# Second runs of an expert behind its first, down weights asked for by ScalarE, and all products of queries and cached keys on VectorE

## The chip, the cores and the metric

The kernel runs on one core of a Trainium2 chip. The metric is device time in microseconds. Three runs of the kernel before took 1522.13, 1525.04 and 1525.75 us, so the median is 1525.04 us.

In what follows PE is TensorE, DVE VectorE, ACT ScalarE, POOL GpSimd and SP SyncE. A name with a q behind it (SPq, ACTq, PEldq) is the sequencer of that engine, which issues DMAs, reads values into registers and branches.

## The reference

One layer of a decoder: 256 prompt rows and 8 rows of 8 sequences that are being decoded (264 tokens, width 1024, float32). Two parts matter here. The first is attention of each new token over 1024 cached keys and values, which lie in 8 pages of 128 rows:

```python
k_past = cache_k[page_table].reshape(DB, past, N_HEADS, HEAD_DIM)
s = jnp.einsum('bqhd,bkhd->bhqk', q, k_all).astype(jnp.float32) * scale + bias
```

The second is a mixture of 32 experts, of which each token takes the 4 with the largest router logits:

```python
top_logits, top_idx = lax.top_k(logits, TOP_K)
top_w = jax.nn.softmax(top_logits, axis=-1)
for e in range(N_EXPERTS):
    gu = x @ w_gate_up[e] + b_gate_up[e]
    gate = jnp.minimum(gu[:, :D_FF], SWIGLU_LIMIT)
    up = jnp.clip(gu[:, D_FF:], -SWIGLU_LIMIT, SWIGLU_LIMIT)
    act = (up + 1.0) * gate * jax.nn.sigmoid(SWIGLU_ALPHA * gate)
    out = out + combine[:, e:e + 1] * (act @ w_down[e] + b_down[e])
```

w_gate_up has 1024 x 2048 numbers for each expert (8 MB), w_down 1024 x 1024 (4 MB). In front of these stand the projections of the input (w_in, 28 MB), a convolution branch and the merging of both branches; behind them a layer norm.

## The kernel before

**The ring.** All large weights and the cache pages go through a ring of 12 places in SBUF, each 128 partitions x 8 KB, so 1 MB. In the expert loop places 0 to 7 take the eight chunks of an expert's gate and up weights (one row of 2048 numbers for a partition), places 8 to 11 (KT is 8) the four chunks of its down weights (two rows of 1024 numbers for a partition). `load_chunk` (line 344) asks for one chunk on SP's queue; 16 is added to `full[place]` when it has landed, and `loaded(place, i)` is the count that item i waits for. TensorE adds one to `weights_used` behind the last product of each chunk, and a place may be loaded again from then on.

**Items and steps.** An expert run on up to 64 of its rows (CAP) is an item. The first 32 items are the experts' first 64 rows in order of experts. Experts with more rows come again behind them, as extra items, so expert 31 is followed by the second run of the first expert that needs one, and its gate, up and down weights are loaded a second time. Item 0 runs inside the routing stage; then come `step(1)`, a loop of `step(i)` for i from 2 on (line 1007), `step(n_items - 1)` and a tail.

A step of TensorE (line 911) runs, in this order, the eight gate and up products of item i (`gate_up`, line 862; chunk c in place c), with small pieces of the neighbouring items between them (turning the selection columns behind chunk 1, scattering item i-2 into the output between chunks 2 to 4, gathering the rows of item i+1 behind 4, turning these behind 6), then the four down products of item i-1 (`down`, line 881) with the turning of item i's gate and up results behind the first of them. So the down weights are wanted once a step, in the last quarter of it. `gather` of the next item, the products of the step and the scatter all have VectorE and ScalarE work between them; ScalarE's last piece of a step is `copy_out` (line 1204), which waits for the last down product and copies the result out of PSUM. `copy_columns` at the start of the next step is ScalarE's next piece, and `scatter` waits for it.

**Who asks for weights.** SP alone, in one order: for each item eight gate and up chunks of the item, then four down chunks of the item before (`load_gate_up`, `load_down`, lines 352 and 357), each as soon as TensorE is done with what lies in its place. The down weights of the last item go to places 0 to 3 instead, which are free by then, and their products to another PSUM bank.

**The list.** VectorE counts each expert's rows beyond 64, 128, 192 and 256, makes a prefix sum and from it the pairs (expert, run) of the extra items; ScalarE stores them to DRAM and loads them back into the list, whose first 32 pairs GpSimd has written, and whose last entry is the number of extra items. From `items_ready` on every engine reads the number of items into a register (line 1240 on ScalarE), and VectorE each item's expert and run. SP reads the list only for the extra items.

**Keys of the cache.** For each of the 8 sequences 8 pages of keys pass through places 4 to 7, two to a place. Even pages are multiplied with the queries by VectorE (`key_scores`, line 1329), odd pages by GpSimd (`key_products`, line 471), and VectorE adds all products over the 64 numbers of a head (line 1317). SP loads the pages and, in the same queue, the columns of w_in for TensorE's projection (line 533) and the queries spread over 128 partitions (q_scratch).

Of the kernel before, what the change touches and what calls it, by code (L numbers as in the profile page):

```python
# [11 lines left out]
P = 128  # L12
# [7 lines left out]
POOL_PAGES = (1, 3, 5, 7)  # L20
# [3 lines left out]
extras_loaded extras_stored pool_consts x_turned x_copied params_turned params_copied smp_products  # L24
small_part small_copied smp_conv_mm logit_mm neg_abs softplus logf_done logf_stored proj_done proj_used q_turned q_copied
q_stored qb_free kv_turned kv_copied kv_stored prodP_full prodP_free scores_done self_done
# [6 lines left out]
acc_init extras_made items_ready b_turned b_copied pad_zeroed sel_ready selw_ready  # L33
# [6 lines left out]
def trunk_step(nc, x_prompt, x_sample, cache_k, cache_v, cache_logf, state_conv, page_table,  # L40
# [26 lines left out]
    extras_scratch = nc.dram_tensor("extras_scratch", [N_EXTRA + 2, 2], I32, kind="Internal").ap()  # L67
# [19 lines left out]
    with ExitStack() as ctx:  # L87
# [33 lines left out]
        items = sb("items", [1, LIST, 2], I32)  # L121
        extra_items = sb("extra_items", [P, 2], I32)
        n_extra_i = sb("n_extra_i", [1, 2], I32)
# [11 lines left out]
        prodP = [early[:, (3 + i) * D:(4 + i) * D] for i in range(2)]  # L135
# [50 lines left out]
        flags, prefix = rt[:, 641:769], rt[:, 769:897]  # L186
        eidx = rt[:, 897:903]
# [8 lines left out]
        weight_sum, shift_1 = v_cols[:, 1216:1248], v_cols[:, 1248:1280]  # L196
        y_rows_1 = [h_nat[:, 0, :], proj[:, 5 * CH:5 * CH + D], h_nat[:, 2, :]]
# [43 lines left out]
        def loaded(place, i):  # L241

            before = 16 * (SEC + 3) if place < 4 else 32 * (K_USES + V_USES) if place < 8 else 32 * V_USES
            return i * 16 + (before if place < 4 else before + 16)

        @block.sync
        def _(sp):
# [154 lines left out]
            def expert_of(i):  # L402
# [1437 lines left out]
```

## Time and profile before

| what | value |
|---|---|
| three runs | 1522.13, 1525.04, 1525.75 us; median 1525.04 us |
| profiled execution | 1525.17 us, of which the span 1523.4 us |
| PE busy | 1437.7 us (94%) |
| DVE busy | 630.0 us (41%) |
| ACT busy | 298.0 us (20%) |
| POOL busy | 93.1 us (6%) |
| bytes moved | 551.97 MB, mean 362 GB/s |
| share of queue q1 (SP) in 16 DMA engines | 91.6% |

The profile is one execution on the chip. Times count from the start of the span; the busy time of an engine is the time in which its instructions ran, without register work, branches and the issue of DMAs. Over the last two thirds of the span both TensorE and the DMA engines are close to full, at 415 to 419 GB/s in nearly every slice. The page's slices also carry the clock that TensorE was granted, as a share of its full 2.4 GHz; over the whole execution it was 0.983.

### The profile page before, as it was taken

To read this page: it belongs to the slowest core of one execution; us is meant where nothing else is said; L and a number is where in the kernel's file an instruction comes from. 1 tells how busy PE (TensorE), PEld (TensorE's weight loads), DVE (VectorE), ACT (ScalarE), POOL (GpSimd) and SP (SyncE) were. 2 spreads that over 40 slices of the span, in tenths; PEclk is the share of its full clock that TensorE was granted. 3 is DMA by queue.
4 is the path that set the end of the run, shared out by engine and by line. 5 is a ranking of instruction groups with operands and counts; after the bars stand their busy time and mean duration, and the time that the engine had idled before them with its cause. 6 is when DMAs were issued, how large, how long until landed. Compare 5 with 4: busy or idle time off the path is not lost.

```text
span 1523.4 us, 21891 instructions
## 1 busy us (share of the span) xinstructions
PE 1437.7 (94%) x6949; PEld 669.3 (44%) x6949; DVE 630.0 (41%) x1384; ACT 298.0 (20%) x746; POOL 93.1 (6%) x78
## 2 busy tenths in 40 slices
PE   8988899999999999999999999999999999999996
PEld 6766686445764333333333333333333333333332
DVE  0597979998234323332232323222322223232323
ACT  1202012445201121121121112112111211121111
POOL 2345520000000000000000000000000000000000
PEclk9999998899998999999999999999999999999998
DMA  9799995893932999999999999999999999999994
GB/s 286 233 355 379 369 302 233 335 383 110 353 111 111 342 387 417 417 418 418 417 418 418 418 416 418 419 418 416 419 418 417 416 419 419 416 417 419 418 415 183
DMA packets 152660, 551.97 MB, mean 362 GB/s; under 512 B 21734, under 2 KB 63263, under 8 KB 117788
## 3 DMA queue, kind: packets, MB, share of 16 engines
q1 hardware_dynamic: 151598, 549.09, 91.6%
q10 hardware_dynamic: 1022, 2.40, 0.4%
q8 instruction: 19, 0.31, 0.1%
q14 instruction: 21, 0.17, 0.0%
HBM read 548.00 MB, written 4.40 MB: 363 GB/s over the span
## 4 chain that ended last, share of the span: by engine, by line
PE 53%; DMA 18%; SPq 15%; DVE 6%; DVEq 4%; issue 2%; ACT 1%; POOL 1%; POOLq 0%; ACTq 0%
PE pb L870 19%; DMA ring<-in_w_gate_up 14%; SPq L344 14%; PE pb L533 9%; PE pb L889 7%; PE pb L819 4%; PE pb L853 3%; DVEq L1323 3%; DMA ring<-in_w_down 2%; PE pb L878 1%; PE pb L626 1%; DVE proj L1380 1%; DVEq L1289 1%; PE pb L725 1%; PE pb L843 1%
## 5 line engine op out<-in xcount | busy, mean ns | idle before, releaser
L870 PE MATMUL pb<-ring,v_nat 128*64 128x512 f32 x2176 | 516.4, 602 | 28.2 <-DMA ring<-in_w_gate_up 24.7
L870 PEld LDWEIGHTS pb<-ring,v_nat 128*64 128x64 f32 x2176 | 140.6, 137 | 308.2 <-issue 235.1
L889 PE MATMUL pb<-ring,proj 128*64 128x512 f32 x1088 | 252.3, 598 | 2.9 <-DMA ring<-in_w_down 1.5
L533 PE MATMUL pb<-xT,ring 128*128 128x264 f32 x1024 | 239.2, 396 | 15.5 <-DMA ring<-in_w_in 15.2
L533 PEld LDWEIGHTS pb<-xT,ring 128*128 128x128 f32 x1024 | 198.9, 195 | 54.3 <-issue 14.5
L1033 ACT COPY v_nat<-pb 128x512 f32<-128x512 f32 (+1 forms) x108 | 63.0, 586 | 624.3 <-PE pb L819 340.3
L889 PEld LDWEIGHTS pb<-ring,proj 128*64 128x64 f32 x1088 | 72.7, 136 | 151.8 <-issue 119.5
L1677 DVE TENSOR_TENSOR xT<-xT,pb 128x264 f32<-128x264 f32 x256 | 92.6, 424 | 95.1 <-PE pb L853 95.1
L1634 DVE COPY v_nat<-pb 128x512 f32<-128x512 f32 x34 | 23.5, 692 | 184.5 <-PE pb L870 184.5
L819 PE MATMUL pb<-proj,v_nat 128*64 128x512 f32 x408 | 94.7, 597 | 0.7 <-DVE v_nat L1570 0.7
L1625 DVE TENSOR_SCALAR lf<-asc 128x128 f32 (+1 forms) x102 | 28.8, 339 | 151.9 <-PE pb L860 151.9
L471 POOL TENSOR_TENSOR ring<-ring 128x1024 f32<-128x1024 f32 x32 | 82.0, 2566 | 93.0 <-DMA ring<-in_cache_k 36.6
L1183 ACT ACTIVATE v_nat<-pb,cpar 128x64 f32<-128x64 f32 x272 | 84.5, 425 | 1.2 <-PE pb L843 1.2
L1644 DVE TENSOR_TENSOR proj<-pb,asc 128x256 f32<-128x256 f32 x136 | 48.2, 417 | 76.0 <-PE pb L878 76.0
L853 PE MATMUL pb<-lf,v_nat 64*128 64x264 f32 x512 | 74.3, 409 | 0.0
L853 PEld LDWEIGHTS pb<-lf,v_nat 64*128 64x128 f32 x512 | 44.1, 186 | 55.6 <-DVE xT L1677 26.0
L1629 DVE TENSOR_SCALAR v_nat<-asc 128x64 f32 (+3 forms) x102 | 19.3, 246 | 118.7 <-PE pb L819 117.8
L1033 ACT COPY proj<-pb 128x264 f32 (+4 forms) x58 | 22.8, 400 | 191.4 <-PE pb L533 168.2
L1317 DVE TENSOR_REDUCE S_smp<-ring 128x1024 f32 x48 | 58.2, 1212 | 3.2 <-issue 3.2
L1380 DVE SCALAR_TENSOR_TENSOR proj<-proj,cw 128x255 f32<-128x255 f32 (+14 forms) x120 | 56.1, 471 | 2.1
L1657 DVE TENSOR_TENSOR proj<-proj 128x512 f32<-128x512 f32 x34 | 23.5, 692 | 77.6 <-PE pb L889 77.5
L819 PEld LDWEIGHTS pb<-proj,v_nat 128*64 128x64 f32 x408 | 29.1, 138 | 58.3 <-issue 56.7
(294 smaller groups left out, 969.7 us busy)
## 6 DMA issues: line engine op xcount, KB each, us to landing
ring<-in_w_gate_up SPq DMA_DIRECT2D x272, 1024.0 KB, 20.1
ring<-in_w_down SPq DMA_DIRECT2D x136, 1024.0 KB, 23.9
ring<-in_cache_k SPq DMA_DIRECT2D x64, 512.0 KB, 6.1
ring<-in_cache_v SPq DMA_DIRECT2D x64, 512.0 KB, 7.0
ring<-in_w_in SPq DMA_DIRECT2D x28, 1024.0 KB, 8.6
ring<-q_scratch SPq DMA_DIRECT2D x8, 512.0 KB, 8.2
ring<-in_w_attn_proj SPq DMA_DIRECT2D x4, 1024.0 KB, 10.6
ring<-in_w_out SPq DMA_DIRECT2D x4, 1024.0 KB, 12.4
```

The lines of the kernel that those rows point to most:

```text
L344: sp.dma_start(ring[:, place, :].rearrange("p (t n) -> p t n", t=2), src).then_inc(full[place], 16)
L471: nc.gpsimd.tensor_tensor(prodP[j % 2], ring[:, 4 + g // 2, (g % 2) * D:(g % 2 + 1) * D], qb[par], ALU.mult).then_inc(sem["prodP_full"], 1)
L533: last = mm(pb[m % 2][:, 0:TOK], w[:, k, (m % 2) * P:(m % 2 + 1) * P], src[:, k, :], start=(k == 0), stop=(k == KT - 1))
L819: last = mm(pb[3][half * CAP:(half + 1) * CAP, :], sel[:, t, :], y_rows_1[t][:, half * 512:(half + 1) * 512], start=t == 2, stop=t == 1)
L853: last = mm(pb[b][:, 0:TOK], out_sb[r, q * P:(q + 1) * P], selT[r, :], start=True, stop=True)
L870: last = mm(pb[b][half * CAP:(half + 1) * CAP, :], lhs, ring[:, place, c0:c0 + 512], start=c == 0, stop=c == KT - 1)
L889: last = mm(pb[b][half * CAP:(half + 1) * CAP, :], act_buf[:, 2 * k + t, :], ring[:, place + k, c0:c0 + 512], start=k == 0 and t == 0, sto ...
L1033: return nc.scalar.copy(out, in_)
L1183: last = nc.scalar.activation(xg[:, j, half * CAP:(half + 1) * CAP], bank(4, 4)[:, j, half * CAP:(half + 1) * CAP], ACT.Identity, bias=b_c ...
L1317: return v.tensor_reduce(S_smp[:, g, bass.ds(s * H, H)], prod.rearrange("p (h d) -> p h d", h=H), X, ALU.add)
L1380: stt(acc, proj[:, bass.ds(u0, SEQ - d)], w_d, acc, ALU.mult, ALU.add)
L1677: tt(accT[:, k, :], accT[:, k, :], pb[b][:, 0:TOK], ALU.add)\
```

## The change

**Second runs.** The list is now in order of experts: the second run of an expert stands directly behind its first. Each item has an expert, a run and the number of the visit (an expert's first item begins a visit, the further ones belong to it). Gate and up weights are loaded once a visit and stay in places 0 to 7 for all of its items. Expert 0's further runs are the exception: they stay at the end of the list as a visit of their own. SP loads the gate and up chunks of expert e as `first_item(e)`, the item with which its visit begins, allows, so it reads this number from the list for each expert. TensorE reads the number of the visit in each step (`visit_of`) for the counts that it waits for.

**Down weights.** SP no longer asks for them, but for those of item 0. ScalarE asks for all four chunks of an item behind `copy_out`, when all four places are free (`load_down`), so it needs no further wait; it reads the item's expert from the list first. The last item's down weights go to places 8 to 11 like all others.

**The list.** VectorE makes prefix sums of the further runs and by comparisons three columns (expert, run, visit) with one item on each partition. TensorE turns them into rows (three products with the identity, within item 0), and VectorE copies these into the list. The store to DRAM and the load back are gone, as is GpSimd's initial list.

**Keys.** GpSimd's products are gone. VectorE makes both products of a place one behind the other, sets the place free behind the second, and then adds both.

```diff
+        def first_item(engine, visit_no):
+            return engine.value_load(items[0:1, 3, bass.ds(visit_no, 1)], min_val=0, max_val=E + N_EXTRA) + 1
+        def last_item(engine):
+            return engine.value_load(items[0:1, 3, LIST - 2:LIST - 1], min_val=0, max_val=N_EXTRA) + E
 # SP
-            def load_down(e, place, i):
-                for k in range(4):
-                    sp.wait_ge(sem["weights_used"], (i - 1) * PLACES + (place + k + 1))
-                    load_chunk(dn_v[bass.ds(e, 1), k, :, :, :].rearrange("o p t n -> (o p) t n"), place + k)
...
+            sp.wait_ge(sem["items_ready"], 1)
             with sp.Fori(2, E) as e:
-                load_gate_up(e, e)
-                load_down(e - 1, KT, e)
-            sp.wait_ge(sem["items_ready"], 1)
-            n_extra = sp.value_load(items[0:1, LIST - 1, 0:1], min_val=0, max_val=N_EXTRA)
-            n_items = n_extra + E
...
-            with sp.If(n_extra):
-                with sp.Fori(E, n_items) as i:
-                    load_gate_up(expert_of(i), i)
-                    load_down(expert_of(i - 1), KT, i)
-            load_down(expert_of(n_items - 1), 0, n_items)
+                load_gate_up(e, first_item(sp, e))
+            n_again = sp.value_load(items[0:1, 3, LIST - 1:LIST], min_val=0, max_val=4)
+            with sp.If(n_again):
+                n = first_item(sp, E)
+                load_gate_up(0, n)
 # GpSimd
-            with pool.Fori(0, NS // 2) as i:
-                for par in range(2):
-                    key_products(i * 2 + par, par, i)
 # TensorE
-            def gate_up(i, c, place):
-                pe.wait_ge(full[place], loaded(place, i))
+            def gate_up(visit_no, c, place):
+                pe.wait_ge(full[place], loaded(place, visit_no))
-            def down(i, place, chunks, b=2):
+            def down(i, loads, chunks, b=2):
+                place = KT
                 pe.wait_ge(sem["act_ready"], i)
                 for k in chunks:
-                    pe.wait_ge(full[place + k], loaded(place + k, i))
+                    pe.wait_ge(full[place + k], loaded(place + k, loads))
+            def visit_of(i):
+                return pe.value_load(items[0:1, 2, bass.ds(i, 1)], min_val=0, max_val=E)
             def step(i, first=False, last=False):
+                now = 1 if first else visit_of(i)
...
+                if c == 2:
+                    pe.wait_ge(sem["list_made"], 1)
+                    pe.wait_ge(sem["yT_copied"], 6)
+                    for r in range(3):
+                        last = mm(pb[7][0:1, r * LIST:(r + 1) * LIST], list_cols[0:LIST, r:r + 1],
+                                  ident[0:LIST, 0:LIST], start=True, stop=True)
+                    last.then_inc(sem["list_mm"], 1)
 # ScalarE
+            def load_down(i):
+                e = act.value_load(items[0:1, 0, bass.ds(i, 1)], min_val=0, max_val=E - 1)
+                for k in range(4):
+                    act.dma_start(ring[:, KT + k, :].rearrange("p (t n) -> p t n", t=2),
+                                  dn_v[bass.ds(e, 1), k, :, :, :].rearrange("o p t n -> (o p) t n"))\
+                        .then_inc(full[KT + k], 16)
-            act.wait_ge(sem["extras_made"], 1)
-            act.dma_start(extras_scratch, extra_items[0:N_EXTRA + 2, :]).then_inc(sem["extras_stored"], 16)
-            act.dma_start(items[0:1, LIST - 1, :], n_extra_i[:, :]).then_inc(sem["extras_loaded"], 16)
...
+            act.wait_ge(sem["items_ready"], 1)
             with act.Fori(2, n_items - 1) as i:
...
                 copy_out(i, PLACES - 1)
+                load_down(i)
 # VectorE
             def key_scores(s, par, n_par):
                 dve.wait_ge(qb_full[par], n_par * 16 + 16)
                 for r in range(4):
                     dve.wait_ge(full[4 + r], s * 32 + 32)
-                    tt(prodD[r % 2], ring[:, 4 + r, 0:D], qb[par], ALU.mult)
-                    if r:
-                        pool_page(s, r - 1)
-                    else:
-                        fence()
-                    add_products(s, 2 * r, prodD[r % 2])
-                pool_page(s, 3)
+                    prods = prodD[r % 2], prodE[r % 2]
+                    for j in range(2):
+                        tt(prods[j], ring[:, 4 + r, j * D:(j + 1) * D], qb[par], ALU.mult)
+                    dve.drain().then_inc(free[4 + r], 1)
+                    for j in range(2):
+                        add_products(s, 2 * r + j, prods[j])
 # VectorE, the list
+            v.tensor_reduce(more[:, 0:E], flags.rearrange("p c e -> p e c"), X, ALU.add)
...
+            v.tensor_tensor_scan(ends, more, more, 0.0, ALU.add, ALU.bypass)
...
+            ts(begun, ends, kidx, None, ALU.is_le)
...
+            stt(list_cols[:, 0:1], again, -float(E), visit, ALU.mult, ALU.add)
+            stt(list_cols[:, 1:2], again, kidx, first, ALU.add, ALU.subtract)
+            v.tensor_copy(list_cols[:, 2:3], visit)
+            dve.drain().then_inc(sem["list_made"], 1)
...
+            dve.wait_ge(sem["list_mm"], 1)
+            v.tensor_copy(items[0:1, 0:3, :].rearrange("o a n -> o (a n)"), pb[7][0:1, 0:3 * LIST])
+            dve.drain().then_inc(sem["items_ready"], 1)
```

## Rows read from the trace of the kernel before

The columns of a timeline are the start and the length in microseconds, engine, line, operation, what is written and read, the count, and in brackets the idle time ahead of it with what ended it. Those of a stretch are its length, the busy time of PE, PEld, DVE, ACT and POOL with the instructions that ended in it, the granted clock, the DMA share and GB/s.

**Rows 1.** The page's part 6: DMA issues, KB, us to landing.

```profile
ring<-in_w_gate_up SPq DMA_DIRECT2D x272, 1024.0 KB, 20.1
ring<-in_w_down SPq DMA_DIRECT2D x136, 1024.0 KB, 23.9
```

**Rows 2.** Busy time by stretch: engines in order, clock, DMA share, GB/s.

```profile
600.00:685.50 85.50, 85.50 (x423) 31.16 (x421) 26.36 (x72) 16.00 (x40) 0.00 (x0) 1.00 1.02 418
862.00:952.30 90.30, 86.86 (x419) 30.03 (x417) 25.69 (x69) 15.45 (x39) 0.00 (x0) 1.00 1.02 418
```

**Rows 3.** Timeline of PE, 598 to 632 and 920 to 985.

```profile
603.18 3.60 PE L870 MATMUL pb<-ring,v_nat 128*64 128x512 f32 x16
...
631.43 1.03 PE L870 MATMUL pb<-ring,v_nat 128*64 128x512 f32 x4
...
921.75 1.94 PE L870 MATMUL pb<-ring,v_nat 128*64 128x512 f32 x8 [0.56 <-DMA ring<-in_w_gate_up]
...
951.83 1.94 PE L870 MATMUL pb<-ring,v_nat 128*64 128x512 f32 x8 [0.55 <-DMA ring<-in_w_gate_up]
```

**Rows 4.** Timeline of SP's queue, 600 to 665 and 925 to 985.

```profile
653.71 6.70 SPq L344 DMA_DIRECT2D ring<-in_w_down  x4
...
945.06 16.35 SPq L344 DMA_DIRECT2D ring<-in_w_down  x4
```

**Rows 5.** DMA queues, 907 to 909: packets, MB, share of 16 engines.

```profile
q1 hardware_dynamic: 199, 0.80, 99.5%
```

**Rows 6.** Timeline of ACT, 600 to 635.

```profile
603.39 0.59 ACT L1033 COPY v_nat<-pb 128x512 f32<-128x512 f32 x1 [2.59 <-PE pb L889]
607.35 0.38 ACT L1033 COPY lf<-pb 128x264 f32<-128x264 f32 x1 [3.37 <-PE pb L860]
```

**Rows 7.** Lines 1240 and 1007: ns min/median/max, first and last start.

```profile
L1240 ACTq TENSOR_LOAD <-items x1: 494/494/494, 508.2 to 508.2; - x1
...
L1007 PEldq COMPARE_BRANCH  x31: 76/208/213, 570.8 to 1461.5; - x31
```

**Rows 8.** DMA queues, 119 to 124, then 124 to 126.

```profile
q10 hardware_dynamic: 313, 1.15, 56.2%
q1 hardware_dynamic: 582, 0.86, 47.1%
...
q10 hardware_dynamic: 177, 0.63, 77.7%
q1 hardware_dynamic: 202, 0.19, 27.2%
```

**Rows 9.** Line 344, a lone request at 419.1.

```profile
DMA to landing us min/median/max: 4.9/4.9/4.9
```

**Rows 10.** Timeline of PE, and busy time of two stretches.

```profile
159.77 7.38 PE L533 MATMUL pb<-xT,ring 128*128 128x264 f32 x32 [2.42 <-DMA ring<-in_w_in]
...
178.44 51.79 PE L533 MATMUL pb<-xT,ring 128*128 128x264 f32 x224 [2.72 <-DMA ring<-in_w_in]
...
160.00:163.00 3.00, 3.00 (x15) 2.54 (x15) 2.65 (x3) 0.00 (x0) 0.57 (x1) 1.00 1.04 378
179.00:182.40 3.40, 3.40 (x9) 2.65 (x8) 3.17 (x4) 0.00 (x0) 0.42 (x1) 0.50 1.04 368
```

**Rows 11.** Timelines of PE and ACT at the tail.

```profile
1494.31 1.94 PE L889 MATMUL pb<-ring,proj 128*64 128x512 f32 x8 [0.87 <-DVE proj L1657]
...
1493.48 0.59 ACT L1033 COPY v_nat<-pb 128x512 f32<-128x512 f32 x1 [3.94 <-PE pb L889]
```

**Rows 12.** Lines 1329 and 1317, and waits (us, times, longest).

```profile
L1329 DVE TENSOR_TENSOR ring<-ring x16: 1224/2230/3314, 56.3 to 202.6; 128x1024 f32<-128x1024 f32 x16
...
L1317 DVE TENSOR_REDUCE S_smp<-ring x48: 1204/1210/1222, 57.7 to 214.3; 128x1024 f32 x48
...
PE pb L533 <- DMA ring<-in_w_in: 15.2, 8, 3.4
...
DVE lf_after L1359 <- DMA asc<-out: 6.7, 1, 6.7
```

More of the change, by code:

```diff
@@ L134, in trunk_step @@
         prodD = [early[:, 2 * D:3 * D], asc[:, 0:D]]
-        prodP = [early[:, (3 + i) * D:(4 + i) * D] for i in range(2)]
+        prodE = [early[:, (3 + i) * D:(4 + i) * D] for i in range(2)]
         x_nat = early[:, 5 * D:8 * D].rearrange("p (t d) -> p t d", d=D)
@@ L185, in trunk_step @@
         counts = rt[:, 609:641]
-        flags, prefix = rt[:, 641:769], rt[:, 769:897]
-        eidx = rt[:, 897:903]
+        flags = rt[:, 641:769].rearrange("p (c e) -> p c e", e=E)
+        more, ends, begun = rt[:, 769:802], rt[:, 802:835], rt[:, 835:868]
+        visit, expert, first, again, chunk = (rt[:, 868 + i:869 + i] for i in range(5))
+        list_cols = rt[:, 880:883]
         iota_f = asc[:, 904:1288]
@@ L918, in step @@
                     pe.wait_ge(sem["xg_ready"], i * KT + KT)
-                gate_up(i, 1, 1)
+                gate_up(now, 1, 1)
                 if first:
@@ L931, in step @@
                     turn_columns(i - 2)
-                    gate_up(i, 2, 2)
+                    gate_up(now, 2, 2)
                     pe.wait_ge(sem["selT_copied"], i - 1)
@@ L943, in step @@
                     gather(i + 1)
-                gate_up(i, 5, 5)
-                gate_up(i, 6, 6)
+                gate_up(now, 5, 5)
+                gate_up(now, 6, 6)
                 if not last:
                     turn_tokens(i + 1)
-                gate_up(i, 7, 7)
-                down(i, KT, range(0, 1))
+                gate_up(now, 7, 7)
+                down(i, i, range(0, 1))
                 turn_gate_up(i + 1)
-                down(i, KT, range(1, 4))
+                down(i, i, range(1, 4))
             def turn_last_tile():
@@ L1009, in _ @@
             step(n_items - 1, last=True)
-            down(n_items, 0, range(0, 1), 1)
+            loads = n_items
+            down(n_items, loads, range(0, 1), 1)
             turn_sums(1)
             turn_columns(n_items - 2)
-            down(n_items, 0, range(1, 2), 1)
+            down(n_items, loads, range(1, 2), 1)
             scatter_rows(n_items - 2, False)
             turn_columns(n_items - 1)
-            down(n_items, 0, range(2, 4), 1)
+            down(n_items, loads, range(2, 4), 1)
             scatter_rows(n_items - 1, True)
@@ L1682, in _ @@
             for c in range(4):
-                ts(flags[:, c * E:(c + 1) * E], counts, float(CAP * (c + 1)), None, ALU.is_gt)
+                ts(flags[:, c, :], counts, float(CAP * (c + 1)), None, ALU.is_gt)
             fence()
-            v.tensor_tensor_scan(prefix, flags, flags, 0.0, ALU.add, ALU.bypass)
+            v.tensor_reduce(more[:, 0:E], flags.rearrange("p c e -> p e c"), X, ALU.add)
             fence()
+            ts(more[:, E:E + 1], more[:, 0:1], -1.0, None, ALU.add)
+            fence()
@@ new lines, in _ @@
+            v.memset(more[:, 0:1], 0.0)
+            fence()
+            v.tensor_tensor_scan(ends, more, more, 0.0, ALU.add, ALU.bypass)
+            fence()
+            stt(ends, ends, float(1 - SLOT0), iota_f[:, 0:E + 1], ALU.add, ALU.add)
+            fence()
+            ts(begun, ends, kidx, None, ALU.is_le)
+            fence()
+            v.tensor_reduce(visit, begun, X, ALU.add)
+            tt(begun, begun, ends, ALU.mult)
+            fence()
+            v.tensor_reduce(first, begun, X, ALU.max)
@@ L1702, in _ @@
-            ts(extra_items[:, 1:2], eidx[:, 1:2], 1.0, None, ALU.add)
-            v.tensor_copy(n_extra_i[:, 0:1], prefix[0:1, 127:128])
-            v.memset(n_extra_i[:, 1:2].bitcast(F32), 0.0)
-            dve.drain().then_inc(sem["extras_made"], 1)
+            ts(items[0:1, 3, 1:E + 2], ends[0:1, :], -1.0, None, ALU.add)
+            ts(items[0:1, 3, LIST - 2:LIST - 1], ends[0:1, E:E + 1], -float(E), None, ALU.add)
+            ts(items[0:1, 3, LIST - 1:LIST], more[0:1, E:E + 1], 1.0, None, ALU.add)
```

74 lines of the change are left out of this document (19 added, 55 removed).

## The prediction

> **What bounds the kernel now.** I read the page first, for where the time lies. Its slices and its chain of waits give two parts: some 540 us of projections, attention and routing, then the expert loop, one item a step, with TensorE and the weight transfers side by side all the way. The page's DMA issues tell the loop's size: 272 transfers for gate and up are 34 items of eight, so two experts have a second run [rows 1]. With the inputs of the reference these are experts 15 (83 rows) and 30 (85); neither is expert 0, which alone would be loaded again.
>
> Then the stretches of the loop. Early TensorE never idles, later it does, and the DMA engines carry the same 418 GB/s in both [rows 2]. The timeline of TensorE gives the two step lengths: 603.18 to 631.43 is 28.25 us, the floor of TensorE; 921.75 to 951.83 is 30.08 us with a wait for the first chunks [rows 3]. The first nine steps run at 28.25, those from 801 us on at 30.12 (median): twelve chunks of 1 MB at the DMA engines' pace. The two differ by 1.87 us; nine steps of that (16.8 us) are the lead that the weights had and lost. So in the later loop the transfers are the bound, with TensorE 1.87 us behind them. The 32 steps that end before the tail reach from 546.67 to 1493.4, 946.8 us.
>
> Last, the queue of SP. Issuing four down chunks takes 6.70 us early, mostly waiting for TensorE, and 16.35 us later, because the queue is then full [rows 4].
>
> **The change part by part.**
>
> Second runs behind the first. Sixteen chunks are not loaded. The pace of gate and up comes from two rows: a packet of the down weights (4 KB) takes 0.160 us of an engine (199 packets, 99.5% of 16 engines for 2 us) [rows 5], so the 64 packets that an engine moves for four down chunks take 10.2 us; the remaining 19.9 us of a 30.12 us step go to 64 packets of 8 KB, 0.311 us each. Sixteen chunks are 39.8 us of transfers. They can't all be won: TensorE has 28.25 us of work in each of 34 items whatever is loaded.
>
> Down weights asked for by ScalarE. Before, each down chunk was asked for by SP as its place came free, in one queue with gate and up, so they went in the order of use. Now ScalarE asks for all four after `copy_out`, when the last down product of the step is done. Times from the start T of the next step: the copy starts at T+0.2, and the next work of ScalarE is at T+4.2 [rows 6]. A value read on ScalarE takes 0.49 us [rows 7], some 0.4 us of register work follows, and four issues at 0.34 to 0.38 us (6.70 us less the waits) with their moves take 2 us: they end near T+3.2, so ScalarE itself has room and that costs nothing. If its queue were full as SP's is, an issue would take 4.1 us (16.35/4), `copy_columns` would be 13 us late, and TensorE, which wants it for `scatter`, would stall; at most four requests lie in ScalarE's queue, half of the twelve that fill SP's, so I take nothing.
>
> What matters is how two queues share the DMA engines. The nearest rows: at 119 to 126 us ScalarE's stores of k and v ran beside a full queue of SP. From 124 to 126, when SP's was blocked in an issue and both had work, 177 packets came from ScalarE's queue and 202 from SP's, though ScalarE's were four times as large: 77.7% against 27.2% of the engines' time. From 119 to 124 it was 313 against 582 [rows 8]. So turns go by packets, one for one or a little worse for ScalarE, not by bytes. In the loop SP's packets are the large ones: with one for one, a down packet waits for one of gate and up, 0.160 + 0.311 = 0.471 us for a pair.
>
> Worked through a step: a lone request lands 4.9 us after its issue [rows 9], of which 2.5 us are its own packets, so about 1.9 us pass before the first packet and 0.5 after the last. ScalarE's first request is out at T+1.2, its packets start at T+3.1. SP's first place is free at T+2, packets at T+4, and from there a chunk is asked for every 2.7 us while it now takes eight pairs (3.8 us), so SP's queue stays full. The down queue is alone for 0.9 us (6 of 64 packets of each engine); the other 58 take 58 x 0.471 = 27.3 us. The fourth chunk has landed at T+31.8. TensorE wants it at T+28.25-1.72 = T+26.5, so a wait of 5.3 us appears at the end of each such step, while gate and up of the next item lie ready.
>
> That wait has a second price. After an idle time of 2.72 us at 178.44 the granted clock was 0.50 for the next 3.4 us; after 2.42 us at 159.77 it stayed at 1.00 [rows 10]. At 1.2 in place of 2.4 GHz the fourth product takes 3.44 in place of 1.72 us. The step becomes 31.8 + 3.4 = 35.2 us, 33.5 if the clock holds. If ScalarE's turns are worse than one for one, the four end with the rest: T+3.1 + 30.1 + 0.5 = T+33.7, a step of 37.1 us. If they are better, down to an equal share of time, the wait is gone (first rival).
>
> The steps: 15, 31 and 33 load no gate and up beside the down chunks and stay at 28.25 us; the other 29 of the 32 are 35.2. 29 x 35.2 + 3 x 28.25 = 1105.5 us, 158.7 more than 946.8.
>
> The tail. The last down chunks were in flight ahead of their use: their first product began 0.9 us after the copy [rows 11]. Now they are asked for at T+1.2 and the first lands 4.9 us later, T+6.1; the other three follow within the work that was there before. Plus 5.5 us (4 to 8).
>
> TensorE reads the visit's number once a step. Nearest row: 0.49 us on ScalarE; the loop's branches on TensorE's sequencer come at 570.8 (first) and 1461.5 (last), 4.1 and 2.4 us ahead of the step's first product [rows 7]. It is covered: 0; without that cover 32 x 0.7 = 22 us.
>
> The list itself. Two small DMA round trips go, some ten short vector operations and three products of 64 columns come, the latter on TensorE while the clock is low: plus 0.5 us (0 to 3). TensorE did not wait for the list before.
>
> Key products. GpSimd's 32 are gone, VectorE makes 32 more. Its own products take 1.22 us at the least and 2.2 us in the median, the additions 1.21 us throughout: the long ones are those that ran beside GpSimd [rows 12]. Without GpSimd 64 products and 64 additions take 64 x 2.43 = 155.5 us, and now they span 159 us (56.3 to 215.5): no gain and no loss of VectorE's pace. Pages come free 2 to 4.5 us earlier in a sample, as both products precede the additions, which lets SP ask earlier for the columns of w_in behind them; TensorE waits 15.2 us for these in all, and VectorE waits 6.7 us for a row that SP sends after them [rows 12]. The second number caps the gain. I take -2 us (-6.7 to +4).
>
> **Sum**, against the profiled execution's 1525.17 us (span 1523.4 and 1.8 around it; the median of the three runs is 1525.04): 1525.2 + 158.7 + 5.5 + 0.5 - 2 = 1688 us.
>
> **The rivals.**
>
> Equal shares. If the queues shared the engines' time equally, the four down chunks would land by T+24.5 and never be waited for; gate and up would take 5 us a chunk meanwhile. TensorE would then begin to wait with four chunks of lead left, not with none: five steps at 28.25 in place of nine (+7 us). Step 16 and about three after it, and 31 to 33, come down to 28.25: 7 x 1.87 = -13 us. With tail, list and keys -2: 1523.5, no change. For it: ScalarE's 56.2% of the time from 119 to 124. Against it: 124 to 126. The Trainium skill's page "DMA: Bandwidth & Descriptors", section "Queues, rings and completion order", has the engines go round the queues by packets of typically 9 to 17 descriptors; were such a packet one request's part on an engine (8 of 8 KB or 16 of 4 KB), the shares would be equal and this rival true. The stretch 124 to 126 speaks against that: SP's request there had 64 packets of 1 KB on an engine and ScalarE's 8, and the counts were about even.
>
> Faster. Chunks arrive in the order of use as before, and the lead won in step 16 lasts nine steps: 13 x 1.87 = -24.3, with the rest 1505 us. It needs down chunks that land early without delaying gate and up; nothing in the rows gives that.
>
> The clock holds through the waits: 33.5 us a step, 29 x 33.5 + 84.8 - 946.8 = +109.5, 1639 us. It is a bound of the forecast, as 37.1 us a step is (1743).
>
> **How the numbers follow.** Forecast (a step of 33.5 to 37.1) 0.62; equal shares 0.22, spread by its small terms over 1510 to 1540, of it 0.09 faster, 0.08 the same, 0.05 slower; faster 0.08; something between 1540 and 1636 0.08. A measurement tells 0.3% (4.6 us) from no change. Faster 0.17, same 0.08, slower 0.75. The range 1515 to 1730 takes in most of the forecast and of the equal shares; the likeliest case's own is 1636 to 1743.
>
> **What would show it.** Right: steps of 33 to 37 us from the first on; TensorE waiting for the down chunks late in a step and not for gate and up; the down chunks landing 7.5 us apart (16 pairs of packets), the first near T+9, the fourth near T+32; SP no longer blocked; mean rate of the loop down to about 360 GB/s; granted clock below 1 in each step; steps 15 and 31 near 28 us. Wrong: down chunks landing within 24 us of T, or steps of at most 30.2 us.

## The result, and the profile after

The changed kernel takes 1579.82 us (median of four runs, 1579.32 to 1580.68) where the kernel before takes 1525.22: a ratio of 1.0363, 95% interval 1.0345 to 1.0381, so 54.6 us slower. The direction was forecast, the size was not: 162.8 us had been forecast. The profiled execution has a span of 1578.9 us, 55.5 more than before.

Where these lie follows from three moments in both traces. The first product of step 2 starts at 546.29 (546.67 before): -0.4 us. From there to the last `copy_out` of the loop, at 1542.43 (1493.48 before), the 32 steps take 996.1 us in place of 946.8: +49.3. From there to the end it is 36.5 us in place of 29.9: +6.6.

The page's DMA issues, to be held against [rows 1]: 16 chunks of gate and up are gone, 132 down chunks are asked for by ScalarE, and both land sooner after their request than before, as no request waits in a full queue any longer.

```profile
ring<-in_w_gate_up SPq DMA_DIRECT2D x256, 1024.0 KB, 12.4
ring<-in_w_down ACTq DMA_DIRECT2D x132, 1024.0 KB, 15.4
```

Yet TensorE waits for the down chunks. The waits of the whole span (total us, times, longest; the columns in w_in and VectorE's row as in [rows 12]):

```profile
PE pb L865 <- DMA ring<-in_w_down: 67.4, 18, 5.8
...
PE pb L508 <- DMA ring<-in_w_in: 12.6, 7, 2.9
...
DVE lf_after L1344 <- DMA asc<-out: 4.4, 1, 4.4
```

No line of gate and up is among them. The timeline of TensorE shows the place, two steps that answer to [rows 3], and one row of the tail:

```profile
864.26 4.11 PE L845 MATMUL pb<-ring,v_nat 128*64 128x512 f32 x16
...
893.01 3.60 PE L845 MATMUL pb<-ring,v_nat 128*64 128x512 f32 x16
...
925.29 3.68 PE L865 MATMUL pb<-ring,proj 128*64 128x512 f32 x8 [5.28 <-DMA ring<-in_w_down]
928.76 1.71 PE L845 MATMUL pb<-ring,v_nat 128*64 128x512 f32 x4
```

```profile
1548.14 3.51 PE L865 MATMUL pb<-ring,proj 128*64 128x512 f32 x8 [5.76 <-DMA ring<-in_w_down]
```

The step from 864.26 has no wait and lasts 28.75 us. The one from 893.01 waits 5.28 us for its fourth down chunk, whose product then takes 3.68 us, and lasts 35.75. In the tail the first down product waits 5.76 us where it waited 0.87 [rows 11]. The busy time by stretch (columns as in [rows 2]) gives these two steps, and step 15, the first run of expert 15, whose gate and up weights stay for the second run:

```profile
864.26:893.01 28.75, 28.75 (x141) 10.46 (x139) 8.56 (x23) 5.15 (x13) 0.00 (x0) 0.98 0.94 387
893.01:928.76 35.75, 30.39 (x142) 10.50 (x140) 8.56 (x23) 5.15 (x13) 0.00 (x0) 0.92 0.97 400
957.68:985.93 28.25, 28.25 (x142) 10.29 (x139) 8.56 (x23) 5.15 (x13) 0.00 (x0) 1.00 0.51 206
```

In the long step 30.39 of 35.75 us are products; at the full clock they are 28.25. So 5.4 us of it are the wait and 2.1 the granted clock of 0.92. Step 15, in which no gate and up are loaded, takes 28.25 us at half the DMA share.

The steps of the whole loop alternate. Of the 32, 13 are long (31.9 to 35.9 us, 34.6 in the mean; each second one, but around the second runs), 18 lie between 28.2 and 29.7 (28.9 in the mean), and the last one, which lacks a gather, is 26.3. That is 13 x 34.6 + 18 x 28.9 + 26.3 = 996 us.

Why one step is short and the next long is in the landings. Times from the start T of a step, from the timelines and the landings of single requests:

```
step from   gate/up of step before    down chunks land      length
            last landed               first      fourth
864.26      T+1.3                     T+6.4      T+26.8     28.75
893.01      T+5.4                     T+10.4     T+32.2     35.75
928.76      (none)                    T+6.3      T+26.0     28.93
985.93      (none)                    T+5.9      T+26.8     28.61
1014.53     T+4.9                     T+9.8      T+31.5     34.93
```

In the table, a step that begins with empty or nearly empty DMA engines has its fourth chunk in time, at T+26 to T+27. It then lasts only some 28.7 us, while gate and up of the next item need until T+33.5 to T+34.1, so the next step begins with some 5 us of them left. Its down packets begin later, the fourth chunk lands near T+32, and it lasts 35 us, long enough for everything to land.

How the sharing goes can be counted. The DMA queues in two stretches (packets, MB, share of 16 engines, as in [rows 8]), first the beginning of the short step, then the middle of the long one:

```profile
q10 hardware_dynamic: 389, 1.53, 100.9%
```

```profile
q1 hardware_dynamic: 569, 4.14, 66.2%
q10 hardware_dynamic: 563, 2.18, 36.2%
```

With both at work 569 packets of SP's queue stand against 563 of ScalarE's (505 and 531 without the small ones of under 512 bytes): about one for one, and 66.2% of the time against 36.2%. And in the short step ScalarE's queue is alone until 870.8, for 373 packets (389 less 16 small ones), 23 of an engine's 64, though SP's first request was out at 866.8. That request landed late by itself:

```profile
L348 SPq DMA_DIRECT2D ring<-in_w_gate_up x1: 342/342/342, 866.8 to 866.8; - x1
...
DMA to landing us min/median/max: 8.6/8.6/8.6
```

8.6 us, where a lone one took 4.9 [rows 9]. In the long step it is ScalarE's queue that begins late. Its first request is out at 894.00; from 894 to 897 SP's queue, with what is left of gate and up, has the engines to itself:

```profile
q1 hardware_dynamic: 168, 1.25, 99.7%
```

The first down packets follow at 897.0, T+4.0, as SP's last are moving. SP's next packets come at T+5.5, and by then 9 of an engine's 64 down packets have gone.

ScalarE's side is as it was worked out: the copy at T+0.26, four issues in 2.08 us, free again at T+3.1, and `copy_columns` not late [rows 6].

```profile
864.52 0.59 ACT L1021 COPY v_nat<-pb 128x512 f32<-128x512 f32 x1 [7.47 <-PE pb L865]
865.28 2.08 ACTq L1217 DMA_DIRECT2D ring<-in_w_down  x4
868.93 0.38 ACT L1021 COPY lf<-pb 128x264 f32<-128x264 f32 x1 [3.83 <-PE pb L835]
```

VectorE's key products, the last answer to [rows 12], all have the length of the short ones of before:

```profile
L1317 DVE TENSOR_TENSOR ring<-ring 128x1024 f32<-128x1024 f32 x48 | 57.2, 1218 | 9.4 <-DMA ring<-q_scratch 5.7 <-issue 3.7
```

### The profile page after: what moved, and what is told of

It is laid out like the page before. It is cut to its first block, busy times and chain, and to the rows that moved or that the text cites. A ratio compares the mean times of both kernels' runs of the same rounds, so it can differ in the third digit from the quotient of the medians.

```text
span 1578.9 us, 22035 instructions
## 1 busy us (share of the span) xinstructions
PE 1455.3 (92%) x6955; PEld 680.9 (43%) x6956; DVE 637.6 (40%) x1421; ACT 298.1 (19%) x747; POOL 10.6 (1%) x44
## 4 chain that ended last, share of the span: by engine, by line
PE 49%; DMA 33%; DVE 8%; DVEq 5%; ACTq 2%; issue 2%; ACT 1%; SPq 0%
DMA ring<-in_w_down 32%; PE pb L845 15%; PE pb L865 11%; PE pb L508 8%; PE pb L794 3%; DVEq L1318 3%; PE pb L828 2%; DVE ring L1317 2%; ACTq L1217 2%; DVE proj L1365 1%; DVEq L1281 1%; PE pb L853 1%; PE pb L601 1%; PE pb L700 1%; DVE proj L1371 1%
## 5 line engine op out<-in xcount | busy, mean ns | idle before, releaser
L865 PE MATMUL pb<-ring,proj 128*64 128x512 f32 x1088 | 273.4, 641 | 67.8 <-DMA ring<-in_w_down 67.4
L845 PEld LDWEIGHTS pb<-ring,v_nat 128*64 128x64 f32 x2176 | 147.6, 140 | 279.0 <-issue 275.9
L865 PEld LDWEIGHTS pb<-ring,proj 128*64 128x64 f32 x1088 | 76.4, 143 | 223.3 <-issue 132.8
L1612 DVE TENSOR_SCALAR v_nat<-asc 128x64 f32 (+3 forms) x102 | 19.3, 246 | 118.8 <-PE pb L794 117.8
L1317 DVE TENSOR_TENSOR ring<-ring 128x1024 f32<-128x1024 f32 x48 | 57.2, 1218 | 9.4 <-DMA ring<-q_scratch 5.7
```

Source lines behind the costliest of these rows:

```text
L845: last = mm(pb[b][half * CAP:(half + 1) * CAP, :], lhs, ring[:, place, c0:c0 + 512], start=c == 0, stop=c == KT - 1)
L865: last = mm(pb[b][half * CAP:(half + 1) * CAP, :], act_buf[:, 2 * k + t, :], ring[:, place + k, c0:c0 + 512], start=k == 0 and t == 0, sto ...
L1317: tt(prods[j], ring[:, 4 + r, j * D:(j + 1) * D], qb[par], ALU.mult)
```

## The experiments

Each kernel below is an edit of the changed kernel, but for the last, which is one of the kernel before. Ratios are against the kernel before, with 95% intervals. Four kernels ask whether the shared engines are the cause and in what way, one what the second runs bring, one whether the alternation is understood, and one prices the keys.

**Gate and up in packets of 4 KB** (`gu_4k`).

```diff
                 for c in range(KT):
                     sp.wait_ge(sem["weights_used"], (i - 1) * PLACES + (c + 1))
-                    load_chunk(gate_up(e, c), c)
+                    for t in range(2):
+                        sp.dma_start(ring[:, c, t * D:(t + 1) * D],
+                                     gu_v[bass.ds(e, 1), c, :, t * D:(t + 1) * D].rearrange("o p n -> (o p) n"))\
+                            .then_inc(full[c], 16)
```

The counts in `loaded` are doubled for places 0 to 7.

> The changed kernel, with each chunk of gate and up weights asked for by SP in two requests of 128 rows of 4 KB, so that its packets are as large as those of the down weights. Theory A (the DMA engines take packets of the two queues in turn, one for one, so 8 KB against 4 KB leaves the down weights a third of the time): the down weights now get half of the time, four chunks need 64 pairs of 2 x 0.160 us = 20.5 us, the fourth lands by T+25 in every step (T is the start of the step), TensorE doesn't wait for it, and the time falls to 1505 to 1530 us. Theory B (ScalarE's queue gets a third of the bytes whatever the packets are, or its requests are slow by themselves): the fourth chunk still lands near T+32 in every second step, 1580 us. That SP issues 16 requests for eight costs it 2.7 us a step, which it has.

1543.14 us, 1.0128 (1.0111 to 1.0145). Queues from 760 to 775, two steps, and the waits:

```profile
q10 hardware_dynamic: 817, 3.15, 52.7%
q1 hardware_dynamic: 823, 3.00, 50.1%
```

```profile
752.22:780.46 28.24, 28.24 (x141) 10.28 (x139) 8.56 (x23) 5.13 (x13) 0.00 (x0) 1.00 1.03 409
780.46:813.50 33.04, 30.24 (x142) 10.58 (x140) 8.56 (x23) 5.14 (x13) 0.00 (x0) 0.95 1.03 410
```

```profile
PE pb L851 <- DMA ring<-in_w_gate_up: 36.0, 17, 2.8
...
PE pb L871 <- DMA ring<-in_w_down: 5.8, 1, 5.8
```

Again one for one, 817 to 823, but with packets of one size that is half of the time for each. The fourth chunk lands by T+25.4 in every step of the loop, and the only wait for a down chunk left is that of the tail. Theory A holds for the mechanism, and theory B falls. The time missed its range all the same, for a reason that the expectation left out: now gate and up are late, 36.0 us in 17 waits of up to 2.8 us, at which the clock falls (0.95). Packets of 4 KB also move a little less: 409 and 410 GB/s in these steps against 418 [rows 2], 0.6 us in a step of 30.

**Gate and up held back** (`gu_held`, then `gu_held2`).

```diff
             def load_gate_up(e, i):
+                sp.wait_ge(full[KT + 2], loaded(KT + 2, i - 1))
                 for c in range(KT):
```

In `gu_held` the count was `loaded(KT + 2, i - 2)`, which is the down weights of one step earlier.

> The changed kernel, with SP's requests for gate and up held back until the third of the four down chunks asked for at the start of the same step has landed; nothing else is changed, and no transfer is dropped. Theory A (a long step comes from gate and up packets that take turns with the down packets; gate and up chunks have 10 us and more to spare): the down chunks land by T+25 in all steps, the steps of 35 us go, all are 28.25 to 30.2 us, 1500 to 1520 us. Theory B (the down weights are late because ScalarE asks for them late, some 28 us ahead of their use, whatever else is in flight; holding gate and up back then makes these late too): steps of 33 us or more remain or new waits for gate and up appear, 1580 us or more.

1578.32 us, 1.0345 (1.0321 to 1.037), with the same long and short steps as the changed kernel. The wait never held anything, so this says nothing on either theory; it is the changed kernel once more, and shows how well its time repeats.

> As gu_held, with the count mended: SP's gate and up requests for an item now wait until the third of the four down chunks that were asked for at the start of this very step has landed (in gu_held they waited for those of the step before, which had always landed, so that nothing was held). Theory A (a step is long when gate and up packets left over from the step before take turns with the down packets from their start on): held back, gate and up start near T+11, down chunks land by T+26 in all steps, no wait for the fourth is longer than 1 us, no step is longer than 30.5 us, 1500 to 1525 us. Theory B (the down weights are late because they are asked for late, whatever else moves): steps of 33 us and more stay, 1570 us or more.

1532.34 us, 1.0041 (1.0025 to 1.0057). The waits, and a step from late in the first half of the loop:

```profile
PE pb L846 <- DMA ring<-in_w_gate_up: 41.1, 38, 1.5
...
PE pb L866 <- DMA ring<-in_w_down: 5.8, 1, 5.8
```

```profile
900.66:931.31 30.65, 28.54 (x142) 10.20 (x140) 8.56 (x23) 5.15 (x13) 0.00 (x0) 1.00 1.01 410
```

No transfer was dropped and none was asked for earlier, and the long steps are gone: the down chunks land by T+26 everywhere, the one wait left is in the tail. So asking 25 us ahead of the use is early enough, and what made the chunks late is what moved beside them. The expectation missed in two points: single steps reach 31.8 us, and the sum is 7 us above its range, since gate and up now come just in time or late (41.1 us in 38 waits, short ones, the clock stays at 1.00).

**Each down chunk asked for as its place comes free** (`down_early`).

```diff
                 gathered(i + 1)
+                load_down(i, e, range(1))
                 sigmoid(i + 1)
+                load_down(i, e, range(1, 4))
                 copy_out(i, PLACES - 1)
-                load_down(i)
```

`load_down` now waits for the place of each chunk; the expert is read before.

> The changed kernel, with ScalarE asking for each down chunk as soon as its own place is free: the first before the sigmoid of the step, the other three behind it and ahead of copy_out, in place of all four behind copy_out. Theory A: the first request goes out some 5 us, the last some 1.5 us earlier; the down packets start 4 to 5 us earlier and still take turns with those of gate and up, so the fourth lands at T+27 or so where it was T+31.8; the long steps shrink from 35.2 us to 28.5 to 30.5, and the time comes to 1505 to 1535 us. Theory B (the wait of the long steps is not set by when the requests go out): 1570 to 1580 us. copy_out comes 0.4 us later, which is wanted only 10 us on: no cost.

1507.9 us, 0.9891 (0.9874 to 0.9908). Waits, and two stretches (three steps of the first kind, one of the later):

```profile
PE pb L845 <- DMA ring<-in_w_gate_up: 15.8, 18, 1.4
PE pb L865 <- DMA ring<-in_w_down: 8.0, 15, 0.8
```

```profile
688.05:775.44 87.39, 85.40 (x420) 30.61 (x418) 25.69 (x69) 15.73 (x39) 0.00 (x0) 1.00 1.02 418
894.36:924.51 30.15, 28.54 (x141) 10.21 (x139) 8.57 (x23) 5.25 (x13) 0.00 (x0) 1.00 1.02 418
```

Theory A. The same two queues share the engines in the same way, and the kernel is 72 us faster than the changed one, because the requests go out earlier (T-7.0 to T+0.3 in a step, in place of T+1.0 to T+2.6): 8.0 us of waits for down chunks in place of 67.4, none over 0.8, and the clock stays at 1.00. The loop becomes what it was before the change, one bound by the transfers (418 GB/s), with fewer of them.

**Down weights asked for by SP again** (`down_on_sp`). ScalarE's `load_down` is taken out, and SP runs over the items:

```diff
+            with sp.Fori(2, n_items) as i:
+                with sp.If(entry(2, i, E) - entry(2, i - 1, E)):
+                    load_gate_up(entry(0, i, E - 1), i)
+                load_down(i - 1)
+            load_down(n_items - 1)
```

`entry` reads the list; `load_down` waits for each place, as before the change.

> The changed kernel, with the down weights asked for by SP again, in the order of use (gate and up of an item, then the down weights of the item before), the second runs still behind the first with their gate and up weights loaded once; the last item's down weights go to places 8 to 11 as in the changed kernel. Theory A (the whole loss comes from the second queue): no step has a wait for down weights of 3 us or more, the steps after each second run are 28.25 us and the others 30.1, and the time is that of the faster rival of the prediction, 1505 us (1500 to 1512). Theory B (part of the loss comes from the new order of items or from TensorE reading the number of the visit): 1520 us or more.

1499.21 us, 0.9837 (0.9821 to 0.9854).

```profile
PE pb L854 <- DMA ring<-in_w_gate_up: 9.9, 18, 0.6
```

```profile
1006.40:1034.66 28.26, 28.26 (x142) 10.29 (x139) 8.57 (x23) 5.14 (x13) 0.00 (x0) 1.00 1.02 418
1292.10:1352.37 60.27, 57.95 (x279) 20.05 (x279) 17.15 (x47) 10.29 (x27) 0.00 (x0) 1.00 1.02 418
```

Theory A, and the fastest kernel of the study: all of the change but the second queue. 9.9 us of waits for gate and up, none of them over 0.6 us, none for down chunks. From the second run of expert 15 on ten steps in a row are at TensorE's 28.25 us, since SP ran ahead while it had nothing to load for that run; then come steps of 30.1, two of them in the second row. The prediction's faster rival had 1505 with a tail of +5.5 us in it; with SP asking for the last down chunks as their places come free there is none of that.

**Second runs loaded again** (`reload`).

```diff
-            with sp.Fori(2, E) as e:
-                load_gate_up(e, first_item(sp, e))
...
+            with sp.Fori(2, n_items) as i:
+                load_gate_up(sp.value_load(items[0:1, 0, bass.ds(i, 1)], min_val=0, max_val=E - 1), i)
...
-                now = 1 if first else visit_of(i)
+                now = i
```

> The changed kernel, with the gate and up weights of a second run loaded again in its new place behind the first run, 16 chunks more; TensorE counts by items. Theory A (the changed loop is bound by the down chunks' way through shared DMA engines, in a pair of steps of 28.8 and 35 us, so bytes of gate and up hardly matter): the two steps of 28.25 us become ordinary ones, 32 us in the mean, and the time rises by 7 us to 1587 (1580 to 1595). Theory B (the loop is bound by bytes): 16 chunks of 2.49 us, 1615 us or more.

1582.08 us, 1.0375 (1.0354 to 1.0396). The 16 chunks that are worth some 20 us in `down_on_sp` are worth next to nothing here: the interval overlaps that of the changed kernel. Theory A: the two steps in question became long ones, 33.3 and 34.6 us, and from the first product of step 2 to that of the last step it is 974.1 us in place of 969.8. That is 4.3 us of the 7 it gave; in this execution the loop also began 4.5 us earlier, at 541.82. The wait for down chunks is much the same as without the 16 chunks:

```profile
PE pb L862 <- DMA ring<-in_w_down: 71.3, 21, 5.9
```

**Down requests behind SP's first** (`down_later`). This asks whether the alternation is understood.

```diff
                 copy_out(i, PLACES - 1)
+                act.wait_ge(sem["weights_used"], (i + 1) * PLACES + 1)
                 load_down(i)
```

> The changed kernel, with ScalarE's four requests of a step sent behind TensorE's first gate and up product of the next step, some 2 us later, so that SP's first request goes out ahead of them. Theory A (what made every second step short is that the down packets had the engines to themselves for 19 to 27 of the 64 packets of an engine, where the prediction had counted 6): now none are alone in any step, all 64 pairs of 0.453 us follow from T+5 or so, the fourth chunk lands near T+34 in every step that loads gate and up, all of these are alike at 36 to 39 us, and the time is 1720 to 1800 us, beyond the forecast of 1688. Theory B (short and long steps alternate whatever the first few packets do; the requests merely come 2 us later): 13 long steps longer by 2 us each, the short ones up to 31 us, 1600 to 1660 us.

1748.25 us, 1.1463 (1.1444 to 1.1482). A step, with its row of busy time, ScalarE's requests and their landings:

```profile
912.12:949.83 37.71, 30.98 (x142) 10.67 (x140) 8.57 (x23) 5.15 (x13) 0.00 (x0) 0.91 0.81 334
```

```profile
912.12 4.19 PE L845 MATMUL pb<-ring,v_nat 128*64 128x512 f32 x16
...
939.13 1.94 PE L865 MATMUL pb<-ring,proj 128*64 128x512 f32 x8 [1.43 <-DMA ring<-in_w_down]
946.36 3.68 PE L865 MATMUL pb<-ring,proj 128*64 128x512 f32 x8 [5.29 <-DMA ring<-in_w_down]
949.83 1.07 PE L845 MATMUL pb<-ring,v_nat 128*64 128x512 f32 x2
```

```profile
915.39 2.32 ACTq L1217 DMA_DIRECT2D ring<-in_w_down  x4
```

```profile
DMA to landing us min/median/max: 9.3/19.3/29.0
```

Theory A. The requests come 2 us later, and the kernel loses 168 us to the changed one. The third and the fourth chunk are waited for in every step that loads gate and up, the steps but the first are alike (36.9 to 39.4 us), and steps 15 and 31, with nothing beside their down chunks, take 28.7 and 28.6. From 913.5 to 918 only SP's queue had packets; its first came at 915.7, so the share of the whole stretch is 36.2%, and that of its last microsecond 97.6%:

```profile
q1 hardware_dynamic: 80, 0.66, 36.2%
...
q1 hardware_dynamic: 49, 0.40, 97.6%
```

One detail of theory A is not so: the down packets are not without any lead. In the step shown they begin at T+6.6, once the packets of SP's first chunk are out, and 9 of an engine's 64 have gone when SP's queue goes on at T+8.3 (6 to 10 in the other steps but the first two). That is no more than in a long step of the changed kernel, and it is so step after step, not in each second one.

**Key products alone, in the kernel before** (`before_keys`): the `key_scores` of the change, GpSimd's products taken out, nothing else.

> The kernel before with this one part of the change alone: all products of queries and cached keys on VectorE, GpSimd's gone. The prediction's step: 1523 us, 2 us less than before (1518 to 1529); VectorE's products 1.22 us each throughout, TensorE's wait for columns of w_in at most a few us shorter. A rival: VectorE is the slower of the two engines for this and the attention part ends later, 1530 us or more.

1523.1 us over 12 runs, 0.9977 (0.9965 to 0.9988), 3.5 us faster.

```profile
PE pb L521 <- DMA ring<-in_w_in: 14.4, 8, 3.3
...
DVE lf_after L1340 <- DMA asc<-out: 4.3, 1, 4.3
```

```profile
L1313 DVE TENSOR_TENSOR ring<-ring x48: 1215/1220/1227, 57.6 to 212.6; 128x1024 f32<-128x1024 f32 x48
```

The products are all of 1.22 us, with no GpSimd beside them, and VectorE alone is no slower than both were. TensorE's waits for w_in come down by 0.8 us, VectorE's for its row by 2.4 [rows 12].

## Why the prediction was right, and where it was wrong

**Right: turns go by packets.** From 202 and 177 packets in a stretch of 2 us [rows 8] the prediction took one for one, 0.471 us for a pair. The loop shows about one for one too, 505 to 531; chunks that share all the way land 7.2 us apart, so 0.45 us a pair. `gu_4k` turned the one thing that this theory says matters, the size of SP's packets, and the shares went from 66 and 36% to half each. The rival of equal shares falls with the first count. The Trainium skill's page "DMA: Bandwidth & Descriptors", section "Queues, rings and completion order", has each engine go round the queues at packet granularity. The trace agrees that bytes don't count. That page's typical packet is 9 to 17 descriptors; here a turn is one packet of the trace (one row of 8 or 4 KB), and the measurement decides. Counted from the times of the single packets between 900 and 915 us, 94% of the down packets start within 0.012 us of the end of a packet of SP's, where 47% would by chance, and 96% of SP's packets within that of the end of a down packet, where 50% would. The starts of each queue repeat every 0.47 us, which is one packet of 8 KB and one of 4 KB; in `gu_4k` they repeat every 0.32 us, two packets of 4 KB.

**Right in its length, in part by luck: a long step.** The prediction's step was T+31.8 for the fourth landing, a wait of 5.3 us, 3.4 us for the fourth product at the lower clock, 35.2 us in all. The step from 893.01 has T+32.2, 5.28, 3.68 and 35.75. The pieces differ and nearly cancel: down packets begin at T+4.0 and not T+3.1, SP's new ones at T+5.5 and not T+4, 9 of 64 are ahead of these and not 6, and a pair takes 0.45 us and not 0.471.

**Wrong: "the down queue is alone for 0.9 us (6 of 64 packets of each engine)", and with it "the other 29 of the 32 are 35.2".** This is the term that failed. It put the first packets of both queues 1.9 us behind their first requests, SP's at T+4. In a step that begins with empty engines the down packets began at T+2.0 to T+2.8 and SP's at T+5.7 to T+7.0 (T+2.75 and T+6.6 in the step from 864.26), and 19 to 27 of an engine's 64 down packets had gone by then (23 in that step). With 41 left the prediction's own sum gives T+6.6 + 41 x 0.45 + 0.5 = T+25.6: no wait. Such a step is short, and so leaves gate and up in flight for the next. In that one the down packets begin at T+2.9 to T+4.1, mostly as the packets left over run out, SP's new ones come at T+5.5 to T+5.7, and only 9 to 14 of 64 are ahead of them. That there are two kinds of step the prediction didn't work out at all: it took one step as the pattern of all and multiplied it. Put together: 13 long steps in place of 29, and 49.3 us in place of 158.7; 16 of the 29 steps that it put at 35.2 show what it named itself as a sign of being wrong, a length of at most 30.2 us. `down_later` tests it from the other side: with SP's request ahead the down packets begin later and with a small lead in every step but the first, the steps are all alike, as the forecast had them, and the time of 1748 is beyond its 1688.

The delay could have been read in the trace of before. The lone request of [rows 9], out at 419.15, has its first packet at 420.1, 1.0 us later and not 1.9. ScalarE's store of 115.49, beside a busy queue of SP, has its first at 118.8, 3.3 us later; from 115.5 to 118.7 no packet is ScalarE's:

```profile
q1 hardware_dynamic: 573, 1.01, 99.5%
```

An estimate with these two delays in the prediction's sum: down packets from T+2.2, SP's from T+5.3, so 3.1 us or 19 packets alone, and the fourth landing at T+5.3 + 45 x 0.471 + 0.5 = T+27.0, a wait of 0.5 us in place of 5.3. The outcome hung on it: some 17 more packets alone, at 0.311 us saved for each, take the forecast wait away, and the prediction had no mechanism for that, only a chance of 0.08 for something between 1540 and 1636. Its range, 1515 to 1730, held the time; the likeliest case's own, 1636 to 1743, did not.

**Right: the clock.** That such a wait would bring the lower level was read from one stretch [rows 10]; 0.92 in a long step, 2.1 us. Shorter waits, up to 1.5 us in `gu_held2` and 1.4 in `down_early`, left it at 1.00.

**Right: ScalarE, the tail, the small ones.** ScalarE's four issues took 2.08 us and delayed nothing. One reading beside this was off: in the trace of before at most eleven of SP's requests are between issue and landing, not twelve, and four is about a third of them, not half; no number of the sum hangs on it. The Trainium skill, on the same page under "Issuing engines are not separate DMA queues", says that asking from several engines only saves the time that it takes to ask; here SP's share of that went from 4.1 us an issue to 0.34, and the bytes moved no faster. The tail is 6.6 us longer (5.5 had been forecast, 4 to 8): its wait is 4.9 us longer, and products behind it are at the lower clock. TensorE's reading of the visit can't be seen: steps without loads take 28.25 us as before. The keys alone are worth 3.5 us (2 had been forecast). The start of the loop moved by -0.4 us where -1.5 had been forecast for keys and list together, but among the kernels of the study that share this front it lies between 541.8 and 546.5, so what the list costs stays open.

**Right, and hidden: the second runs.** Their 16 chunks were priced at 39.8 us of transfers and 24.3 us of time, if chunks arrive in order of use. `down_on_sp` against `before_keys` is 0.9837 against 0.9977, some 21 us, with whatever the new list costs in it. In the changed kernel that gain went off the critical path: with the down chunks late the loop is not bound by bytes (387 and 400 GB/s in the two steps shown), and `reload` shows that 16 chunks more or less hardly count there.

So the change joins a gain of some 25 us with a loss of some 80, and the loss is all in who asks for the down weights, and when. The version to keep is `down_on_sp`, 1499 us.

## What to carry to other kernels

The two queues that feed the same DMA engines took turns by packets here, so the transfer with rows half as large got half as much beside its rival, though it was the more urgent one; where order of use matters, one queue in that order is the safer form, and a second queue wants requests some us earlier. Before multiplying one step of a loop, work out what it leaves in flight for the next: here a short step made the next one long. And where a forecast hangs on the first few microseconds of a race between two queues, give the other outcome a price of its own.

## What was not expected of the hardware

A queue that asked while the other was at work, or had just asked, got its first packet late, whichever it was. In most short steps of the changed kernel, with SP's queue empty, ScalarE's first packet came 1.0 to 1.1 us after its request. SP's came 3.5 to 4.1 us after its own, as in the step from 864.26: request at 866.8, 1.6 us behind ScalarE's first, no packet until 870.8. In `down_later`, with the order turned, ScalarE's request was out at 915.39 and its queue had no packet up to 918; its first chunk landed 9.3 us after the request, where a first request into empty queues took 5.3.

The queues need not be empty for this. In `gu_held2` gate and up of the step before are still moving when most steps begin, and ScalarE's first packet then came 3.4 to 3.6 us after its request; in the step from 900.66, with the request at 901.64, the queues from 901.7 to 905 show SP's alone:

```profile
q1 hardware_dynamic: 204, 1.42, 102.2%
```

In `gu_4k` it was 3.6 to 3.7 us. It is not a fixed number of packets that passes first: in `gu_held2` some 170 of SP's went by meanwhile, in `gu_4k` some 337 of half the size. What holds the second one back was not tried.
